# Transposed probabilities in three banks with the value product two tiles behind, outputs of the first head pair moved among the second's maxima, and a regrouped end

## The diff under test

- A pair's eight transposed tiles go to three banks: tiles 2 and 5 use a bank of the scores' ring (`work`), the others the two `turn` banks. `pt_hi` and `pt_lo` get a third buffer each. The value product of tile i - 2 is issued behind the transposes of tile i.
- ScalarE's Tanh of the gates comes one tile later in its queue.
- The first pair's outputs are scaled and split between the maxima of the second pair. Before, this was done at the end of the first pair.
- Two rotations of branch C move into branch B's first pair. In branch D the keys are transposed ahead of the queries. The even heads' probabilities of A and B get a buffer with windows packed.
- In the norms the epsilon is added to the running sum, the inverse root has nine dependent steps in all where it had ten (eleven with the epsilon's), and the factor is spread by `transpose`, not by a float32 matmul with the identity.
- At the end of the kernel the factor is multiplied in over groups of four tiles, the residual is added over pairs of tiles, and pairs are stored, in part from ScalarE's queue.

```diff
+IN_WORK = {("prob", _b, 2 * _j + _i // NT, _i % NT) for _b in BR for _j in range(2) for _i in (2, 5)}
+TURN_RING = [n for n in TURN if n not in IN_WORK]
+RING_AT = {n: i for i, n in enumerate(TURN_RING)}
...
+        def turned(name):
+            if name in IN_WORK:
+                return work[(WORK_AT[("odd", name[1], name[2] // 2)] + 2) % 3]
+            return turn[RING_AT[name] % 2]
+        def high_part(b, h, k):
+            i = (NT * (h % 2) + k) % 3
+            return third_hi[b] if i == 2 else pt_hi[:, i, :]
+        def low_part(h, k):
+            i = (NT * (h % 2) + k) % 3
+            return third_lo if i == 2 else pt_lo[:, i, :]
...
@@ TensorE: wait_turn @@
-                p = t - 2
+                if TURN[t] in IN_WORK:
+                    _, b, h, _ = TURN[t]
+                    pe.wait_ge(exp_done, at(l, 64, score_number(b, h | 1, NT - 1) + 1))
+                    return
+                p = RING_AT[TURN[t]] - 2
...
@@ TensorE: spread @@
-                    mm = pe.matmul(turn[t % 2][:, P * tt:P * tt + P], view(r_out[:, tt:], [[0, P]]), ident, start=True, stop=True)
+                    mm = pe.transpose(turned(TURN[t])[:, P * tt:P * tt + P], view(r_out[:, tt:], [[0, P]]), ident)
...
@@ TensorE: head_pair @@
-                    if i:
-                        values(l, b, *tiles[i - 1])
+                    if i > 1:
+                        values(l, b, *tiles[i - 2])
                     if i == SHARE_AFTER:
                         turn_share(l, b, j)
+                values(l, b, odd, NT - 2)
                 values(l, b, odd, NT - 1)
...
@@ ScalarE: head_pair @@
                     exponent(l, b, odd, t)
+                    if (j, t) == (1, 0):
+                        output_high(l, b, 0)
...
-                    gate_tanh(l, b, gate_point(b, even, 4 + i))
-                    if i == SHARE_AFTER + 1:
+                    if i:
+                        gate_tanh(l, b, gate_point(b, even, 3 + i))
+                    if i == SHARE_AFTER + 2:
                         cross_even(l, b, j)
...
-                output_high(l, b, j)
-                if (b, j) != ("B", 1):
-                    gate_tanh(l, b, gate_point(b, even, 12))
+                gate_tanh(l, b, gate_point(b, even, 11))
+                cross_odd(l, b, j)
+                if j:
+                    output_high(l, b, j)
...
@@ VectorE: root @@
-                for i in range(3):
-                    step(l, dve.scalar_tensor_tensor(out=t, in0=v, scalar=-0.5, in1=y, op0=ALU.mult, op1=ALU.mult))
-                    step(l, dve.tensor_tensor(t, t, y, ALU.mult))
-                    e = dve.scalar_tensor_tensor(out=y, in0=t, scalar=1.5, in1=y, op0=ALU.add, op1=ALU.mult)
...
+                step(l, dve.tensor_tensor(t, v, y, ALU.mult))
+                step(l, dve.tensor_tensor(t, t, y, ALU.mult))
+                step(l, dve.tensor_scalar(p, t, 0.375, -1.25, ALU.mult, ALU.add))
+                step(l, dve.tensor_tensor(t, p, t, ALU.mult))
+                step(l, dve.scalar_tensor_tensor(out=y, in0=t, scalar=1.875, in1=y, op0=ALU.add, op1=ALU.mult))
+                step(l, dve.scalar_tensor_tensor(out=t, in0=v, scalar=-0.5, in1=y, op0=ALU.mult, op1=ALU.mult))
+                step(l, dve.tensor_tensor(t, t, y, ALU.mult))
+                e = dve.scalar_tensor_tensor(out=y, in0=t, scalar=1.5, in1=y, op0=ALU.add, op1=ALU.mult)
...
@@ VectorE: last_output @@
-                for i, d in enumerate(tiles):
-                    dve.tensor_tensor(kept_h[:, d, cols], kept_h[:, d, cols], factor(l, "post_ffn", half), ALU.mult).then_inc(scaled, 1)
-                    if half and d < LAST_DVE:
-                        dve.wait_ge(scaled, first + i + 1)
-                        dve.tensor_tensor(x[:, d, cols], x[:, d, cols], kept_h[:, d, cols], ALU.add).then_inc(x_done, 1)
+                r = view(factor(l, "post_ffn", half), [[0, LAST_GROUP], [1, S // 2]])
+                for i, d in enumerate(range(0, KD, LAST_GROUP) if half == 0 else range(KD - LAST_GROUP, -1, -LAST_GROUP)):
+                    tiles = slice(d, d + LAST_GROUP)
+                    dve.tensor_tensor(kept_h[:, tiles, cols], kept_h[:, tiles, cols], r, ALU.mult).then_inc(last_scaled, 1)
+                if half:
+                    dve.wait_ge(last_scaled, 2 * KD // LAST_GROUP)
+                    for d in range(0, LAST_GROUP, 2):
+                        dve.tensor_tensor(x[:, d:d + 2, cols], x[:, d:d + 2, cols], kept_h[:, d:d + 2, cols], ALU.add).then_inc(last_added, 1)
...
@@ VectorE: head_pair @@
                     maximum(l, b, odd, t)
+                    if (j, t) == (1, 0):
+                        scale_output(l, b, 0)
+                    if (j, t) == (1, 1):
+                        output_low(l, b, 0)
+                    if (b, j) == ("B", 0) and t in (1, 3):
+                        c_rotation(l, 2 + t // 2)
...
-                dve.wait_ge(joined, at(l, 16, 2 * pair_number(b, j) + 2))
-                dve.wait_ge(share_kept, at(l, 8, pair_number(b, j) + 1))
-                dve.tensor_tensor(pv[:, :], pv[:, :], share(j), ALU.mult).then_inc(pv_scaled, 1)
-                output_low(l, b, j)
-                if (b, j) != ("B", 1):
-                    gate_scale(l, b, gate_point(b, even, 12))
+                if j:
+                    scale_output(l, b, j)
+                    output_low(l, b, j)
```

More of the change, by code:

```diff
@@ L110 @@
 for _b in BR:
-    TURN += dict(D=[("latent", c) for c in range(3)] + [(x, h) for h in range(4) for x in ("Dq", "Dk")],
+    TURN += dict(D=[("latent", c) for c in range(3)] + [(x, h) for h in range(4) for x in ("Dk", "Dq")],
                  B=["Bv0", "Bv1"], C=[("C", c) for c in range(3)]).get(_b, [])
@@ L137 @@
     SPLIT += dict(D=[("latent", c) for c in range(3)] + [("V", "D", t) for t in range(NT)]
-                  + [(x, h) for h in range(4) for x in ("Dq", "Dk")],
+                  + [(x, h) for h in range(4) for x in ("Dk", "Dq")],
                   A=["Aq0", "Aq1", "Ak0", "Ak1"] + [("V", "A", t) for t in range(NT)],
@@ L283, in program @@
     pt_lo = sb("pt_lo", [P, 2, S], F32R, Z + 52 * K)
+    third_at = dict(D=Z + 20 * K, A=Z + 45 * K, B=Z + 45 * K, C=Z + 85 * K)
+    third_hi = {b: sb(f"third_hi_{b}", [P, S], F32R, third_at[b]) for b in BR}
+    third_lo = sb("third_lo", [P, S], F32R, Z + 96 * K)
     QT, KT = Z + 56 * K, Z + 72 * K
@@ L291, in program @@
     rpb = sb("rpb", [P, 2, 512], F32, KT + 12 * K)
+    even_ab = sb("even_ab", [P, 1280], F32, Z + 40 * K)
     odd_a = sb("odd_a", [P, 1280], F32, QT + 15 * K)
@@ L416, in program @@
         scaled = sem("scaled")
+        last_scaled = sem("last_scaled")
+        last_added = sem("last_added")
         x_done = sem("x_done")
@@ L514, in _ @@
                         sp.dma_start(params[:, :], params_in[l, :, :]).then_inc(params_in_place, 16)
[L517 to L526, removed]
+            for i, d in enumerate(range(0, KD, 2)):
+                sp.wait_ge(x_pool, i + 1)
+                sp.dma_start(out[:, d:d + 2, HALVES[0]], x[:, d:d + 2, HALVES[0]]).then_inc(stored, 16)
+            for i, d in enumerate(range(LAST_GROUP, KD, 2)):
+                sp.wait_ge(x_pool, KD // 2 + i + 1)
+                sp.dma_start(out[:, d:d + 2, HALVES[1]], x[:, d:d + 2, HALVES[1]]).then_inc(stored, 16)
+            sp.wait_ge(stored, 16 * KD)
         @block.gpsimd
@@ L573, in _ @@
                 if l == L - 1:
-                    for half, tiles in enumerate((range(KD), range(LAST_DVE, KD))):
-                        for i, d in enumerate(tiles):
-                            pool.wait_ge(scaled, at(l, 4 * KD, 2 * KD + KD * half + i + 1))
-                            pool.tensor_tensor(x[:, d, HALVES[half]], x[:, d, HALVES[half]], kept_h[:, d, HALVES[half]], ALU.add).then_inc(x_pool, 1)
+                    for half, tiles in enumerate((range(0, KD, 2), range(LAST_GROUP, KD, 2))):
+                        cols = HALVES[half]
+                        for d in tiles:
+                            group = d // LAST_GROUP if half == 0 else KD // LAST_GROUP
+                            pool.wait_ge(last_scaled, group + 1)
+                            pool.tensor_tensor(x[:, d:d + 2, cols], x[:, d:d + 2, cols], kept_h[:, d:d + 2, cols], ALU.add).then_inc(x_pool, 1)
         @block.tensor
@@ L651, in wait_turn @@
                     pe.wait_ge(mix_factor, at(l, 1, 1))
+                elif n[0] == "spread" and (l, n[1]) == (L - 1, "post_ffn"):
+                    pe.wait_ge(last_scaled, (n[2] + 1) * KD // LAST_GROUP)
                 elif n[0] == "spread":
@@ L740, in turn_tiles @@
                 for i, src in enumerate(sources):
-                    mm = pe.transpose(turn[t % 2][0:rows, P * i:P * i + P], src, ident)
+                    mm = pe.transpose(turned(TURN[t])[0:rows, P * i:P * i + P], src, ident)
                 mm.then_inc(turn_done, 1)
@@ L765, in turn_prob @@
                     a = P * (k - window(b, q)[0])
```

(77 more changed lines are left out.)

40 lines of the change are left out of this document (19 added, 21 removed).

## What the kernel has to compute

```python
def dense_block_attention(q, k, v, scale):          # branches C and D; A and B are windowed
    ...
        sc = jnp.einsum('bqhgd,bkhd->bhgqk', qblk, k) * scale
        p = jax.nn.softmax(sc, axis=-1)
        return jnp.einsum('bhgqk,bkhd->bqhgd', p, v)

def rms_norm(x, g):
    return x * lax.rsqrt(jnp.mean(x * x, axis=-1, keepdims=True) + EPS) * g

for l in range(2):
    m = hybrid_mixer(rms_norm(x, ln_pre_mix[l]), ...)   # 4 branches, gated by sigmoids, then w_out
    x = x + rms_norm(m, ln_post_mix[l])
    h = rms_norm(x, ln_pre_ffn[l])
    x = x + rms_norm((silu(h @ w_g) * (h @ w_u)) @ w_down, ln_post_ffn[l])
```

## Where the time went without the edit

| | before |
|---|---|
| time, median of 3 runs | 1724.72 us (1723.7 to 1724.93) |
| the profiled execution: time, span | 1726.28 us, 1724.4 us |
| TensorE matmuls (PE) busy | 1678.4 us, 97% |
| TensorE weight loads (PEld) busy | 1403.5 us, 81% |
| VectorE (DVE) busy | 829.4 us, 48% |
| ScalarE (ACT) busy | 464.6 us, 27% |
| GpSimd (POOL) busy | 1096.2 us, 64% |
| mean granted TensorE clock | 0.995 |

### One profiled run, no edit

How to read it: one execution, slowest core, us unless ns; L and a number is a source line. 1 busy time by engine, 2 the same in 40 slices (tenths; PEclk the granted TensorE clock), 3 DMA queues, 4 the chain that set the end, 5 groups by cost and what they waited for, 6 DMA issues and landing times. The chain is left out here.

```text
span 1724.4 us, 22190 instructions
## 1 busy us (share of the span) xinstructions
PE 1678.4 (97%) x8614; PEld 1403.5 (81%) x8614; DVE 829.4 (48%) x1527; ACT 464.6 (27%) x1063; POOL 1096.2 (64%) x1216
## 2 busy tenths in 40 slices
PE   7999999999999999999999999999999999999997
PEld 6778787777898888888977787977778988888886
DVE  6654558654566444300266535576554564443002
ACT  3441422434251111100244415134342411111000
POOL 8635557454679777677675365564536797766774
PEclk9999999999999999999999999999999999999998
DMA  5213222221213222222332131221122222222222
GB/s 213 74 49 110 65 95 74 74 73 50 98 52 120 98 98 98 82 94 92 115 116 74 49 121 51 98 74 53 70 74 74 99 98 98 98 98 75 101 93 74
DMA packets 27464, 151.42 MB, mean 88 GB/s; under 512 B 3611, under 2 KB 6939, under 8 KB 13504
## 3 DMA queue, kind: packets, MB, share of 16 engines
q1 hardware_dynamic: 23600, 141.22, 22.8%
q10 hardware_dynamic: 3760, 8.78, 1.6%
HBM read 147.88 MB, written 4.70 MB: 88 GB/s over the span
## 5 line engine op out<-in xcount | busy, mean ns | idle before, releaser
L540 POOL TENSOR_SCALAR w_hi<-raw 128x512 fp32r<-128x512 f32 (+3 forms) x576 | 365.8, 644 | 601.4 <-DMA raw<-stream 601.2
L544 POOL TENSOR_TENSOR w_lo<-raw,w_hi 128x512 fp32r<-128x512 f32 (+3 forms) x576 | 711.4, 1245 | 0.0
L590 PE MATMUL work<-h_hi,w_hi 128*128 128x512 f32 (+1 forms) x576 | 218.5, 379 | 1.3 <-DVE h_lo L1403 1.0
L591 PE MATMUL work<-h_lo,w_hi 128*128 128x512 f32 (+1 forms) x576 | 217.3, 377 | 0.0
L592 PE MATMUL work<-h_hi,w_lo 128*128 128x512 f32 (+1 forms) x576 | 217.3, 377 | 0.0
L709 PE MATMUL main<-h_hi,w_hi 128*128 128x512 f32 x512 | 208.7, 408 | 0.0
L709 PE MATMUL main<-h_lo,w_hi 128*128 128x512 f32 x512 | 207.2, 405 | 0.0
L709 PE MATMUL main<-h_hi,w_lo 128*128 128x512 f32 x512 | 205.8, 402 | 0.0
L590 PE MATMUL work<-act_hi,w_hi 128*128 128x512 f32 (+1 forms) x396 | 145.0, 366 | 0.0
L591 PE MATMUL work<-act_lo,w_hi 128*128 128x512 f32 (+1 forms) x396 | 144.7, 365 | 0.0
L592 PE MATMUL work<-act_hi,w_lo 128*128 128x512 f32 (+1 forms) x396 | 144.7, 365 | 0.0
(11 more groups left out here) (282 smaller groups left out, 3193.9 us busy)
## 6 DMA issues: line engine op xcount, KB each, us to landing
raw<-stream SPq DMA_DIRECT2D x106, 1024.0 KB, 4.8
raw<-stream SPq DMA_DIRECT2D x32, 704.0 KB, 3.9
raw<-stream SPq DMA_DIRECT2D x4, 832.0 KB, 4.5
x<-x_in ACTq DMA_DIRECT2D x4, 512.0 KB, 11.7
t_line<-t_first ACTq DMA_DIRECT2D x2, 1024.0 KB
rpb<-rpb_line ACTq DMA_DIRECT2D x32, 64.0 KB, 2.9
out<-x SPq DMA_DIRECT2D x16, 128.0 KB, 1.7
bias_b<-t_line ACTq DMA_DIRECT2D x2, 768.0 KB, 4.4
```

What stands on the lines that cost most here:

```text
L540: pool.tensor_scalar(w_hi[:, slot, parts[q]], raw[:, slot, parts[q]], 1.0, 0.0, ALU.mult, ALU.add).then_inc(piece_hi, 1)
L544: e = pool.tensor_tensor(w_lo[:, slot, part], raw[:, slot, part], w_hi[:, slot, part].bitcast(F32), ALU.subtract)
L590: pe.matmul(dst, a_hi, b_hi, start=first, stop=False, **kw)
L591: pe.matmul(dst, a_hi, b_lo, start=False, stop=False, **kw)
```

## Expected

TensorE, busy 1678.4 of 1724.4 us, was taken as the bound, leaving only its waits and the serial tail. 12 + 2 + 2.6 + 1 = 17.6 us, less 2, gave 1724.7 - 15.6 = 1709 us, 8 in 10 between 1699 and 1719.

## Measured

New time over old: 0.9848, so faster.

The changed kernel takes 1697.82 us (median of 4, 1697.18 to 1698.07); the kernel before took 1724.21 us beside it. The ratio is 0.9848 (95% interval 0.9835 to 0.986): 26.4 us less. The forecast was 15.6 us less, and 1699 was the low end of its range.

The account below looks back on a forecast made before the run.

Parts of the forecast that it names:

- Waits of value products for low parts: Attention stages: issuing value products two tiles behind, with third bank and parts, wins 12 us of 16.8 us of weight-load waits.
- First scores: First score matmuls waiting for VectorE's maxima: moving the first pair's outputs and the later Tanh win 2 us of 5.0.
- Norms besides the end: Norms other than the last, where TensorE idles: about 1 us won.
- The end: Serial tail: shorter VectorE chain, one-pass spread and fewer dependent steps win 2.6 us.
- Between column sums and spread: Serial tail, 1712.02 to 1714.35 us: nine dependent steps in place of eleven save 0.4 us.
- the 0.6 forecast: Serial tail: the spread (1.21 us), as a transpose with one pass instead of two, takes 0.6 us less.
- VectorE's chain: Serial tail, 1715.65 to about 1721.07 us: wide groups with fewer starts take 3.8 us instead of 5.4.
- 2 us for new small waits: Whole kernel: a deduction of 2 us from the summed gain of 17.6 us.
- the risk: Second pairs' maxima: output work delays score banks by roughly 1.2 us in each of eight pairs; about 1729 us, slower 0.04.

## Afterwards

### Why the prediction missed

The prediction said 1709 us (1699 to 1719), 15.6 us less; measured were 1697.8 us and 26.4 less. The direction was right, the size was not, and one cause got another's credit. The main cause of the outcome is that TensorE, which sets the end nearly throughout, stands less in the attention stages. The traces show 26.9 us (without one fall of the clock in the kernel before and with the last spread at the same clock in both). Of these, 11.8 lie in the transposes and value products and 6.8 in the scores. With the value product's lag and the Tanh's slot put back together, the kernel took 1710.92 us, with the first pair's outputs put back alone 1703.40.

**Waits of value products for low parts: 12 us of 16.8 forecast.** The size was right and its causes were not, so the match is luck in part. The waits fell from 16.8 to 4.6 us, and the phases by 11.8 us. The credit was wrong: it went to the two tiles' lag and the third bank, while the later Tanh had only a share in a term of 2 us for the first scores. With the lag alone put back to one tile the kernel took 1702.59 us and 4.3 us returned in these phases. With the Tanh alone put back one slot earlier it took 1705.46 us and 7.4 returned (of which up to 2.4 together with VectorE instructions that happened to run long), with both 13.1. The lag works mostly in D and C (1.9 and 1.4 of its 4.3 us), the slot in A and B (3.1 and 4.3). The prediction took the chain from high part to low part as pure latency. The traces show a third link in A and B: in its old slot the Tanh waits 1.89 us at the head of ScalarE's queue for VectorE's scaling, in the kernel before too, and the next high part waits behind it. The slack of a further tile was also not the same everywhere: the prediction said about 1.4 us for four transposes, three or four gate matmuls and two products, and one such tile of C lasts 1.84 us (425.50 to 427.34 in the kernel before), while a tile of A, with fewer transposes, lasts 1.26 us (193.32 to 194.58 in the changed kernel).

**First scores: 2 us of 5.0 forecast, 6.8 measured.** This is the first of the two largest misses. The prediction read the row that names VectorE's maxima (5.0 us, none over 0.4), and exactly that row is 5.0 us in both kernels. The long stops were in the row of the same matmul put down to "issue" (10.9 us, up to 1.2; now 7.3, up to 0.4) and in one for a feature (3.7 us, now gone). With the first pair's outputs alone back at the pair's end, 4.0 us returned in the scores and the "issue" row rose to 11.0 us. With two rotations of branch C alone back ahead of B's first pair the kernel took 1700.79 us, 2.7 us returned, and so did 3.4 us of the wait for a feature. The prediction had no term for these rotations at all.

**Norms besides the end: 1 us forecast, 4.5 measured.** The second large miss. The prediction took TensorE's work as unchanged and counted norms only "where TensorE idles". But the spread is TensorE's own work, and where TensorE is the bound each microsecond of it counts. A spread over four tiles took 0.89 us of the chain before and 0.44 after:

```profile
1378.69 0.89 PE turn L693 x8
```

```profile
1352.56 0.44 PE turn L722 x4
```

There are four such and eight of half the size, so 4 x 0.45 + 8 x 0.23 = 3.6 us, one of the eight at the end. Another 0.6 us came where TensorE waits for the factor, between column sums and spread at the border of the layers. With the old norms and D's old order put back the kernel took 1703.79 us, and 4.1 of the 4.5 us returned; what won the other 0.4 is open. The Trainium skill, Perfetto Trace Analysis, "Transposes", advises to use transpose for a logical transpose and not a standard matmul; the trace agrees. The factor that TensorE: Matmul & The Clock Gate, "Terms", of the Trainium skill gives for float32 is 4; here it is 2 (eight instructions became four, 0.11 us apart in both), and the measurement decides.

**Branch D's order: nothing forecast, 1.9 measured.** With the keys transposed first and the gate's scaling out of the way, D's transposes stand 3.7 us where they stood 6.0. With that order put back the 6.0 and the 1.9 us returned. It was listed in the change and left out of the sum.

**The end: 2.6 us forecast, 1.9 measured.** Between column sums and spread 0.41 us (2.95 to 2.54), as forecast. From spread to the first multiply the two traces differ by 0.79 us (1.30 to 0.51), but 0.26 of that is the clock: where it was at 1.2 GHz for the new spread as for the old, the stretch took 0.77 us. So the transpose won 0.53 us of the 0.6 forecast. VectorE's chain was the term that came out too large: 5.4 to 4.8 us, not 3.8. The two adds of 512 columns took 2.40 us while GpSimd made the same adds on other tiles (the first took 0.73 us, the second 1.75). The remaining 0.35 us lie in the stores. No run put the end's grouping back, so this split is read from the traces alone.

**2 us for new small waits: none were measured.** Nor did the risk come that the outputs among the maxima would hold up score banks: the score phases got shorter in every second pair but D's, which stayed the same, and no stage of the kernel became longer by over 0.2 us.

So the gap of 11.3 us between 15.6 and 26.9 is 4.8 (scores), 3.5 (norms), 1.9 (D) and 2.0 (the subtraction), less 0.9 for the end and the value products. What stays open: the third bank's own share, at most 1.9 us in D's first pairs by the trace of before, was not tried alone, nor were the packed buffers, the copy's later place and the grouped end.

### What to carry to other kernels

Where one engine is the bound all through, its waits must be summed over every row of an instruction, those put down to "issue" too, and its own cheap instructions count wherever they stand. In an in-order queue ask of each instruction not what it takes but what it waits for: a short one with a late input holds up everything behind it, and one slot later may be worth more than another buffer. A change of many parts needs a term for each part of the diff, even the reorderings.

### What the runs showed of the hardware

An elementwise VectorE instruction of 128x256 float32 with two operands in SBUF took 0.41 us with GpSimd idle, 0.79 us beside GpSimd's weight split, and up to 1.51 us where it met a GpSimd instruction of two operands for 1.2 us. Longer instructions of this kind alone moved a stage by 1.1 us between kernels that do not differ there. Not every overlap costs: beside 0.38 us of GpSimd's one-operand instruction one took 0.43 us in the kernel before. The Trainium skill, GPSIMD Engine Reference, "Specifications", names such a contention on the SBUF interfaces for VectorE instructions with two SBUF inputs; the trace agrees, as far as two timelines can show it.

TensorE's clock fell for 3.4 us to a granted 1.2 GHz in one execution of the kernel before, 1.6 us after a stop of TensorE of 1.61 us; that the stop was the cause is not shown. Another fall of 3.4 us lies at the border of the layers in five of the eight traces (at 861.46 us in the changed kernel's) and costs nothing that shows: the kernel with the lag put back had none there, and its stages around it are equal within 0.03 us. And at the end of the kernel, the same two instructions of the last spread took 0.42 us before the clock fell and 0.68 us after it.
